# Gated spatial branch: value half projected with tokens on partitions, layer norm by ScalarE row sums

## The diff under test

The weights of units 10 and 11 are laid out so that tokens are the output's partitions, 512 channels wide. ScalarE puts the gelu on both banks straight out of PSUM with a row sum each, then squares with a row sum; VectorE normalizes in two operations. The weight and offset of the norm are put on behind the spatial matmuls: `ws` is summed over its tokens by a matmul with ones, times `ln_b`, into the bias, and `ln_g` multiplies the spatial result. The stages `gelu`, `ln` and `v_T` are gone, their units go to `var` and `spatial`.

```diff
 PLAN = (
-    ("xs_T", 1), ("xdt", 1), ("conv4", 1), ("conv5", 1), ("gelu", 1), ("conv6", 1), ("mean", 1), ("conv7", 1), ("var", 1),
-    ("ln", 1), ("v_T", 1), ("spatial", 2), ("pool_out", 2), ("short", 1), ("z", 1), ("cb0", 1), ("cb1", 3),
+    ("xs_T", 1), ("xdt", 1), ("conv4", 1), ("conv5", 1), ("conv6", 1), ("mean", 1), ("conv7", 1), ("var", 3),
+    ("spatial", 3), ("pool_out", 2), ("short", 1), ("z", 1), ("cb0", 1), ("cb1", 3),
...
 # ScalarE, mixer_unit
+                if u == U_V:
+                    pass
+                elif u == U_V + 1:
+                    used(b + u)
+                    for t in range(TT):
+                        A(vT[:, t, :], bank(2 + t), ACT.Gelu_apprx_tanh, accum_out=v_sum[:, t, :]).then_inc(S["win_done"], 1)
+                    act.wait_ge(S["win_done"], IN_UNITS * layer + U_V)
+                    A(flat(proj[:, GU:GU + 4, :]), flat(proj[:, GU:GU + 4, :]), ACT.Gelu_apprx_tanh).then_inc(S["gelu_done"], 1)
...
 # ScalarE, stages
-                elif kind == "gelu":
-                    A(flat(proj[:, GV:GV + 4, :]), flat(proj[:, GV:GV + 4, :]), ACT.Gelu_apprx_tanh).then_inc(S["gelu_done"], 1)
-                    A(flat(proj[:, GU:GU + 4, :]), flat(proj[:, GU:GU + 4, :]), ACT.Gelu_apprx_tanh).then_inc(S["gelu_done"], 1)
                 elif kind == "var":
-                    act.wait_ge(S["var_sum"], layer + 1)
-                    A(stat[:, 0:TT], bank(7)[:, 0:TT], ACT.Sqrt, bias=C_("eps"), scale=1.0 / 512).then_inc(S["v_std"], 1)
-                elif kind == "v_T":
-                    A(flat(tmp[:, 8:12, :]), bank(4, 2), ACT.Copy).then_inc(S["v_T_sb"], 1)
+                    act.wait_ge(S["v_less"], layer + 1)
+                    for t in range(TT):
+                        A(v_dev[:, t, :], vT[:, t, :], ACT.Square, bias=v_less[:, t, :], accum_out=v_var[:, t, :]).then_inc(S["v_dev"], 1)
+                    act.wait_ge(S["v_dev"], TT * (layer + 1))
+                    A(v_dev_std, v_var, ACT.Sqrt, bias=C_("eps"), scale=1.0 / 512).then_inc(S["v_std"], 1)
...
 # VectorE, stages
                 elif kind == "mean":
-                    link(V.tensor_scalar(v_mean, bank(7)[:, 0:SEQ], 1.0 / 512, None, ALU.mult))
-                    for t in range(4):
-                        last = V.tensor_tensor(v_[:, t, :], v_[:, t, :], v_mean, ALU.subtract)
-                    link(last)
-                    V.tensor_tensor(flat(v_sq), flat(v_), flat(v_), ALU.mult).then_inc(S["dev_sq"], 1)
+                    dve.wait_ge(S["win_done"], IN_UNITS * layer + U_V + 2)
+                    V.tensor_scalar(v_less, v_sum, -1.0 / 512, None, ALU.mult).then_inc(S["v_less"], 1)
+                    dve.wait_ge(S["ws_sum"], layer + 1)
+                    for n in range(4):
+                        V.scalar_tensor_tensor(P_("gm_bias", n * P, P), bank(7)[:, n * P:(n + 1) * P], P_("ln_b", n, 1),
+                                               P_("gm_bias", n * P, P), ALU.mult, ALU.add)
                 elif kind == "var":
...
-                    for t in range(TT):
-                        last = V.tensor_scalar(v_diag[:, t * P:(t + 1) * P], C_("ident"), stat[:, t:t + 1], None, ALU.mult)
-                    last.then_inc(S["v_diag"], 1)
-                elif kind == "ln":
-                    for t in range(4):
-                        last = V.scalar_tensor_tensor(v_[:, t, :], v_[:, t, :], P_("ln_g", t, 1), bank(7)[:, 0:SEQ], ALU.mult, ALU.mult)
-                    link(last)
-                    for t in range(4):
-                        last = V.tensor_scalar(v_[:, t, :], v_[:, t, :], P_("ln_b", t, 1), None, ALU.add)
+                    for t in range(TT):
+                        last = V.tensor_scalar(vT[:, t, :], vT[:, t, :], v_less[:, t, :], v_dev_std[:, t, :], ALU.add, ALU.mult)
                     last.then_inc(S["v_norm"], 1)
                 elif kind == "spatial":
-                    for t in range(TT):
-                        last = V.tensor_tensor(v_[:, :, t * P:(t + 1) * P], tiles(bank(6, 2))[:, :, t * P:(t + 1) * P],
-                                               tiles(P_("gm_bias"), P), ALU.add)
+                    for n in range(4):
+                        offset = P_("gm_bias", n * P, P).rearrange("p (a n) -> p a n", a=1).broadcast_to([P, TT, P])
+                        last = V.scalar_tensor_tensor(tiles(v_[:, n, :], P), tiles(tiles(bank(6, 2))[:, n, :], P), P_("ln_g", n, 1),
+                                                      offset, ALU.mult, ALU.add)
...
 # TensorE
-                if u < IN_UNITS:
+                if u in (U_V, U_V + 1):
+                    if u == U_V:
+                        pe.wait_ge(S["win_done"], IN_UNITS * layer + U_V - 2)
+                    wide_unit((b + u) % RING, 2, h_hi, h_lo, 4 * (u - U_V), u == U_V, u > U_V)
+                elif u < IN_UNITS:
...
                 elif kind == "mean":
-                    for k in range(4):
-                        last = mm(bank(7)[:, 0:SEQ], C_("ones"), v_[:, k, :], k == 0, k == 3)
-                    last.then_inc(S["mean_sum"], 1)
-                elif kind == "var":
-                    for t in range(TT):
-                        for k in range(4):
-                            last = mm(bank(7)[:, t:t + 1], v_sq[:, k, t * P:(t + 1) * P], C_("ones", 0, 1), k == 0, k == 3)
-                    last.then_inc(S["var_sum"], 1)
-                elif kind == "ln":
-                    mm(bank(7)[:, 0:SEQ], C_("ones"), v_diag, True, True).then_inc(S["v_rstd"], 1)
-                elif kind == "v_T":
+                    mm(bank(7), C_("ones"), P_("ws"), True, True).then_inc(S["ws_sum"], 1)
+                elif kind == "spatial":
                     pe.wait_ge(S["v_norm"], layer + 1)
-                    for t in range(TT):
-                        for n in range(4):
-                            last = nc.tensor.transpose(bank(4 + t)[:, n * P:(n + 1) * P], v_[:, n, t * P:(t + 1) * P], C_("ident"))
-                    last.then_inc(S["v_T"], 1)
```

More of the change, by code:

```diff
@@ L48 @@
 IN_UNITS = N_PROJ // 2
+U_V = GV // 2
 EARLY = ("a", "c", "d")
@@ L169, in trunk @@
         y_sq = proj[:, 8:16, :]
-        vT = flat(tmp[:, 8:12, :]).rearrange("p (t c) -> p t c", t=TT)
-        v_sq = tmp[:, 12:16, :]
+        vT, v_dev = (tiles(flat(tmp[:, n:n + 4, :]), 512) for n in (8, 12))
+        v_sum, v_less, v_var, v_dev_std = (tiles(stat[:, n:n + TT], 1) for n in (0, 2, 4, 6))
         sums_a, sums_b, pooled = pool_tmp[:, 0:4, :], pool_tmp[:, 12:16, :], pool_tmp[:, 20:24, :]
-        v_diag, v_mean = tmp[:, 8, :], tmp[:, 9, :]
         diag = scr[:, 0:SEQ]
@@ L253, in trunk @@
             "sq_done", "sq_added", "wdt_hi", "wdt_lo", "norm_sum", "std_done", "diag_done", "rstd_ps", "h_done", "h_hi_done", "h_lo_done", "dt_sum", "dt_row", "dt_raw",
-            "win_done", "gelu_done", "mean_sum", "dev_sq", "var_sum", "v_std", "v_diag", "v_rstd", "v_norm", "v_T", "v_T_sb",
+            "win_done", "gelu_done", "ws_sum", "v_less", "v_dev", "v_std", "v_norm",
             "ws_masked", "s_done", "pooled", "pool_out", "a_sc", "a_exp", "da_done", "masks_done", "dt_w", "dt_ln", "conv_acc", "conv_done",
@@ L447, in stage @@
                         A(proj[:, XBC + t, :], scr[:, (t % 4) * SEQ:(t % 4 + 1) * SEQ], ACT.Silu, bias=P_("ssm_b", t, 1)).then_inc(S["conv_done"], 1)
-                elif kind == "gelu":
-                    act.wait_ge(S["win_done"], IN_UNITS * layer + 12)
-                    A(flat(proj[:, GV:GV + 4, :]), flat(proj[:, GV:GV + 4, :]), ACT.Gelu_apprx_tanh).then_inc(S["gelu_done"], 1)
-                    A(flat(proj[:, GU:GU + 4, :]), flat(proj[:, GU:GU + 4, :]), ACT.Gelu_apprx_tanh).then_inc(S["gelu_done"], 1)
                 elif kind == "var":
-                    act.wait_ge(S["var_sum"], layer + 1)
-                    A(stat[:, 0:TT], bank(7)[:, 0:TT], ACT.Sqrt, bias=C_("eps"), scale=1.0 / 512).then_inc(S["v_std"], 1)
-                elif kind == "v_T":
-                    act.wait_ge(S["v_T"], layer + 1)
-                    A(flat(tmp[:, 8:12, :]), bank(4, 2), ACT.Copy).then_inc(S["v_T_sb"], 1)
+                    act.wait_ge(S["v_less"], layer + 1)
[3 more added lines that the diff above has]
+                    A(v_dev_std, v_var, ACT.Sqrt, bias=C_("eps"), scale=1.0 / 512).then_inc(S["v_std"], 1)
                 elif kind == "spatial":
@@ L806, in stage @@
                 elif kind == "mean":
-                    dve.wait_ge(S["mean_sum"], layer + 1)
-                    link(V.tensor_scalar(v_mean, bank(7)[:, 0:SEQ], 1.0 / 512, None, ALU.mult))
-                    for t in range(4):
-                        last = V.tensor_tensor(v_[:, t, :], v_[:, t, :], v_mean, ALU.subtract)
-                    link(last)
-                    V.tensor_tensor(flat(v_sq), flat(v_), flat(v_), ALU.mult).then_inc(S["dev_sq"], 1)
+                    dve.wait_ge(S["win_done"], IN_UNITS * layer + U_V + 2)
[4 more added lines that the diff above has]
```

(54 more changed lines are left out.)

## The program it belongs to

```python
def gmlp_mixer(uv, ln_g, ln_b, w_s, s_bias):
    uv = jax.nn.gelu(uv)
    u, v = jnp.split(uv, 2, -1)
    mu = jnp.mean(v, -1, keepdims=True)
    var = jnp.mean(jnp.square(v - mu), -1, keepdims=True)
    v = (v - mu) * lax.rsqrt(var + EPS) * ln_g + ln_b
    v = v.reshape(bsz, nb, GM_BLOCK, GM_GROUPS, GM_GROUP_DIM)
    ws = jnp.where(tril, w_s, 0.0)
    s = jnp.einsum("gts,bnsgc->bntgc", ws, v) + s_bias.T[None, None, :, :, None]
    return u * s.reshape(bsz, L, GM_WIDTH)
```

## Baseline

| what | value |
|---|---|
| time, median of 3 (lowest to highest) | 1944.27 us (1943.65 to 1946.18) |
| the profiled execution: time / span | 1946.46 us / 1944.6 us |
| PE busy | 1888.2 us, 97% |
| PEld busy | 1640.5 us, 84% |
| DVE busy | 1477.2 us, 76% |
| ACT busy | 1173.1 us, 60% |
| POOL busy | 313.3 us, 16% |
| DMA, mean | 263 GB/s |

### Its profile

How to read it: one execution, slowest core, us unless ns; L and a number is a source line. 1 busy time by engine, 2 the same in 40 slices (tenths; PEclk the granted TensorE clock), 3 DMA queues, 4 the chain that set the end, 5 groups by cost and what they waited for, 6 DMA issues and landing times.

```text
span 1944.6 us, 27985 instructions
## 1 busy us (share of the span) xinstructions
PE 1888.2 (97%) x10637; PEld 1640.5 (84%) x10637; DVE 1477.2 (76%) x1312; ACT 1173.1 (60%) x939; POOL 313.3 (16%) x256
## 2 busy tenths in 40 slices
PE   6999999999999999999999999999999999999997
PEld 6999878899989998778788888888888878888785
DVE  5775667745565775676788988898889888898887
ACT  4555454333335445544677777677776776777775
POOL 1047660000000156920510000000000000000000
PEclk9999999999999999999999999999999999999999
DMA  5444444345543444446599999999999999999994
GB/s 223 174 152 152 173 165 173 138 179 188 178 165 131 174 172 162 146 170 251 199 363 367 359 370 351 361 364 371 360 360 353 381 346 358 374 360 370 355 358 161
DMA packets 71490, 510.80 MB, mean 263 GB/s; under 512 B 7936, under 2 KB 8192, under 8 KB 10368
## 3 DMA queue, kind: packets, MB, share of 16 engines
q1 hardware_dynamic: 70128, 505.15, 69.0%
q0 software_dynamic: 1296, 4.72, 0.6%
HBM read 507.74 MB, written 2.10 MB: 262 GB/s over the span
## 4 chain that ended last, share of the span: by engine, by line
PE 73%; DVE 10%; ACT 6%; POOL 6%; issue 4%; DMA 0%; DVEq 0%; SPq 0%; ACTq 0%; POOLq 0%
PE psum L1270 71%; DVE weight_lo L679 3%; POOL proj_r L1219 3%; POOL proj_r L1220 3%; ACT weight_hi L376 2%; DVE weight_lo L646 2%; DVE scr L792 2%; ACT weight_hi L395 2%; PE psum L1680 1%; ACT y_hi L527 1%; DVE scr L787 1%; ACT proj L447 1%; DVE proj L1013 0%; DMA weight_raw<-mix_w 0%; DVE proj L670 0%
## 5 line engine op out<-in xcount | busy, mean ns | idle before, releaser
L1270 PE MATMUL psum<-weight_hi,y_hi 128*128 128x512 f32 x1440 | 572.3, 397 | 14.1 <-DVE weight_lo L679 11.2
L1270 PE MATMUL psum<-weight_hi,y_lo 128*128 128x512 f32 x1440 | 563.3, 391 | 0.0
L1270 PE MATMUL psum<-weight_lo,y_hi 128*128 128x512 f32 x1440 | 562.5, 391 | 0.0
L646 DVE TENSOR_TENSOR weight_lo<-weight_raw,weight_hi 128x2048 fp32r<-128x2048 f32 x141 | 324.5, 2303 | 236.6 <-ACT weight_hi L376 235.8
L679 DVE TENSOR_TENSOR weight_lo<-weight_raw,weight_hi 128x2048 fp32r<-128x2048 f32 x165 | 377.7, 2289 | 95.7 <-ACT weight_hi L395 95.6
L395 ACT ACTIVATE weight_hi<-proj 128x2048 fp32r<-128x2048 f32 x169 | 324.2, 1925 | 127.5 <-PE psum L1270 127.5
L679 DVE TENSOR_TENSOR weight_lo<-proj,weight_hi 128x2048 fp32r<-128x2048 f32 x169 | 385.6, 2289 | 12.1 <-ACT weight_hi L395 10.6
L1270 PE MATMUL psum<-h_hi,weight_hi 128*128 128x256 f32 x1248 | 359.6, 288 | 9.1 <-DVE h_lo L649 6.4
L1270 PE MATMUL psum<-h_lo,weight_hi 128*128 128x256 f32 x1248 | 356.1, 285 | 0.0
L1270 PE MATMUL psum<-h_hi,weight_lo 128*128 128x256 f32 x1248 | 356.0, 285 | 0.0
L376 ACT ACTIVATE weight_hi<-weight_raw 128x2048 fp32r<-128x2048 f32 x141 | 268.7, 1908 | 142.9 <-PE psum L1270 140.8
(11 more groups left out here) (280 smaller groups left out, 1881.2 us busy)
## 6 DMA issues: line engine op xcount, KB each, us to landing
proj<-moe_w SPq DMA_DIRECT2D x169, 1024.0 KB, 6.2
weight_raw<-moe_w SPq DMA_DIRECT2D x165, 1024.0 KB, 5.9
weight_raw<-mix_w SPq DMA_DIRECT2D x108, 1024.0 KB, 4.8
weight_raw<-ff_w SPq DMA_DIRECT2D x33, 1024.0 KB, 4.7
first_raw<-moe_w SPq DMA_DIRECT2D x2, 1024.0 KB, 5.8
par<-par_in SPq DMA_DIRECT2D x2, 768.0 KB, 9.6
x<-x_in SPq DMA_DIRECT2D x2, 512.0 KB, 4.5
token_rows<-x POOLq DMA_DIRECT2D x2, 512.0 KB, 3.2
```

What stands on the lines that cost most here:

```text
L646: V.tensor_tensor(lo[:, slot, :], raw[:, slot, :], hi[:, slot, :].bitcast(f32), ALU.subtract).then_inc(lo_done, 1)
L1270: return nc.tensor.matmul(o, a, b_, start=start, stop=stop, skip_group_check=True, **k)
```

## Timing with the edit

About level: a run takes 0.38% less time than it did.

The changed kernel takes 1937.95 us (median of 7 runs, 1936.58 to 1938.80), the kernel before, run beside it, 1944.92 us (7 runs, 1943.65 to 1946.18). The ratio is 0.9962, with a 95% interval of 0.9951 to 0.9974: faster by 7.0 us. That lies inside the range that was given, but it is only about half of the 13.3 us that were forecast.

The account below looks back on a forecast made before the run. TensorE's work and idle time were taken as the bound: layer 0 gains 5.3 - 1.2 + 1.4 + 2.0 = 7.5 us, layer 1 gains 6.0 us, giving 1931 us, range 1926 to 1939.

Parts of the forecast that it names:

- The matmuls of mean and variance are removed: On TensorE, per layer: removing these matmuls saves 1.9 us for the mean and 1.8 us for the variance.
- The idle time for weight splits stays as it was: TensorE's idle time for splits stays about unchanged, since a round of convolution and splits remains longer than a TensorE unit.
- The wait of 2.0 us for the diagonal goes: In layer 0, the spread's 2.0 us wait for VectorE's diagonal goes, as nothing round-trips between the engines there.
- The two wide units save 1.4 us: Each unit has 24 matmuls at about 0.215 us instead of 48 at 0.122 us; 1.4 us less for both.
- the spread: Spread of the reciprocal deviation on TensorE, 256 wide: its removal saves 0.7 us per layer.
- the new sum of the spatial weights: Added TensorE work per layer: one 512-wide sum, estimated at 1.2 us from the 0.7 us of a 256-wide spread.
- Less is to win in layer 1: The same 50 matmuls took 6.44 us, against 7.95 in layer 0, so less wait to win: 6.0 us gained.
- The gelu hides: On ScalarE, gelu and its table loads fall into the time waiting for the next convolution; counted as nothing.
- The slower end that was feared: Gelus held until the second wide unit ends delay the next silu and split some 9 us per layer: 1948 us; slower 0.07.
- GpSimd moves with TensorE: GpSimd, setting the pace after TensorE, starts on a copied-out unit, so the gain should reach the end.

## Review

### Why the prediction was right in direction and almost twice too large

The forecast was 1931 us, a gain of 13.3 us; 7.0 us were measured. Its method was to price the change by TensorE's work and waits in each layer: 5.5 us less work and 2.0 us less waiting in layer 0, 1.5 us less than that in layer 1.

**The main cause of the measured outcome.** The change takes about 4.6 us of work per layer from TensorE. Where TensorE is the limit, nearly all of that counts: with GpSimd's pooling held until the convolutions are done, in the kernel before and in the changed one alike, the change is worth 10.2 us (1937.2 against 1927.0 us), and the stretch of a layer from the transposes of `xs` to the second group of `seg` inputs is 4.4 us shorter in both layers; the other 1.5 us lie outside these stretches and stay unexplained. As made, the change brings only 7.0 us, because VectorE delivers the weight split of unit 17 late: TensorE waits 3.5 us for it in each layer and runs behind the wait at a granted clock of 0.79 over 8 us. GpSimd's pooling, which runs beside VectorE there, makes the split late: with the pooling held the wait was gone and the changed kernel took 1927.0 us, a ratio to the kernel before of 0.9914 (0.9901 to 0.9928) in place of 0.9962. Running beside the pooling costs the kernel before less: 4.9 and 3.4 us of the stretch in its two layers, against 5.3 us in each layer of the changed kernel.

In each layer's stretch the forecast was 3.5 us too high (7.5 and 6.0 us against 4.0 and 2.5 us): 2.2 us for the longer wait for a weight split, 0.9 us for work that shrank by less, and 0.4 us for a new wait.

The steps one by one:

- *The matmuls of mean and variance are removed, and that counts.* They are gone, but in the changed kernel their 3.5 us per layer stood ahead of the late split and became part of the wait for it. With as many matmuls put back into the changed kernel, it took 1934.3 us, no longer than without them (1938.0 us).
- *The idle time for weight splits stays as it was.* This is the step that failed. This wait was 1.3 us per layer and became 3.5 us. I argued that a round of convolution and splits stays as long as it was, and had seen that it is longer than a unit; but then TensorE with less work must wait more. With the stage for the gelu gone, the convolutions also stand earlier in the order, so `conv6` now runs ahead of GpSimd's pooling and `mean` and `conv7` beside it: `conv7` took 5.4 us from its first to its last operation, and 3.3 us with the pooling held. In the kernel before the pooling had run beside `conv6`, which took 6.6 us, and 3.3 us with the pooling held.
- *The wait of 2.0 us for the diagonal goes.* Right: nothing waits there any more. But it did not bring its 2.0 us, as the longer wait for the split stands in its place: all that TensorE waits for between the transposes of `xs` and the second group of `seg` inputs went from 4.4 to 5.0 us.
- *The two wide units save 1.4 us.* Mis-sized: they took 10.9 us (83.91 to 94.81 us) where two others take 2 x 5.77, so they save 0.6 us. The distance of 0.215 us between matmuls had come from a stretch of the chain that merges several kinds; in these units it is 0.227 us. The other terms were off by 0.2 to 0.3 us each way: a busy time includes the end of the pipeline, and the mean held TensorE for about 1.7, not 1.9 us, the spread for 0.5, not 0.7, the new sum of the spatial weights for 0.9, not 1.2 us. Together the work shrank by about 4.6 us, not by 5.5.
- *Less is to win in layer 1, since less was waited for there.* The size came out right, 1.5 us, but by luck, as the reading was wrong. The same 50 matmuls took 7.95 us in layer 0 and 6.44 us in layer 1, but the wait ahead of them was 2.0 us in both; the granted clock differed, 0.81 and 1.00. The changed kernel has the lower clock in both layers, so the clock's 1.5 us are lost anew in layer 1. The sum closes: layer 0, 4.6 less work and 0.6 more waiting, 4.0 us; layer 1, a further 1.5 us for the clock, 2.5 us. Both are what the traces show, one of each kernel.
- *The gelu hides.* Right: table load, two gelus with row sums, the third gelu and the next table load lie between 94.5 and 99.3 us, and the silu behind them starts at 99.69 us after 0.40 us of waiting for VectorE's convolution. The slower end that was feared, a silu pushed back by some 9 us per layer, did not come.
- *GpSimd moves with TensorE.* Right in the main: its short-convolution branch started 3.0 us earlier in layer 0 and lasted 1 us longer, and TensorE had one new wait of 0.4 us for what hangs on it.

The Trainium skill, page "SBUF — State Buffer", section "Who interferes with whom", says that VectorE and GpSimd share a pair of ports, that it is locked for a whole instruction, and that VectorE's copy and tensor_scalar in their two-port modes, and its operations with two SBUF inputs, can contend for it. The trace of the changed kernel agrees: VectorE's operation on two columns, a tensor_scalar, ended at 114.44 us and GpSimd's operation, begun ahead of it, at 114.41 us.

Open: why in the kernel before the clock fell behind the wait of 2.0 us in layer 0 and not in layer 1 was not settled. Each reading of the clock at these places is from a single trace, so how the loss divides between waiting and clock is less sure than the loss itself.

### What to carry to other kernels

Before you count work taken from the busiest engine, look for the next place where it waits for another one: what was removed ahead of that place turns into waiting while that place stays late, and only what was removed behind it counts. A change of order moves operations under other engines, so look at what GpSimd runs at the new time of each VectorE operation on the loop that feeds TensorE. And ask whether a difference between two layers is a wait or a clock before you book it as a wait.

### What the runs showed of the hardware

An idle gap of TensorE cost more than its length. Behind the wait of 3.5 us the granted clock was 0.79 over the next 8 us in both layers, and with 3.5 us of useless matmuls put ahead of the wait, which filled it, the clock was 1.00 and the stretch of the layer got shorter by 2.1 and 1.5 us. The Trainium skill, page "TensorE: Matmul & The Clock Gate", section "HAM oscillation — how this bites in real kernels", describes waits between bursts of matmuls behind which the engine starts at the lower clock; these traces agree for the gap of 3.5 us. A gap of 2.0 us, in the kernel before, was followed by 0.81 in one layer and by 1.00 in the other.

A VectorE operation on two columns lasted 1.85 us beside GpSimd's pooling and 0.16 us without it; six convolution operations of some 255 columns lasted 4.26 us beside it and 2.70 us without.
